# Two of four k tiles of the whole pieces are split in the expert blocks of 64 slots

**Trace summary.** How to read it: one execution, slowest core, us unless ns; L and a number is a source line. 1 busy time by engine, 2 the same in 40 slices (tenths; PEclk the granted TensorE clock), 3 DMA queues, 4 the chain that set the end, 5 groups by cost and what they waited for, 6 DMA issues and landing times.

```text
span 1349.6 us, 17717 instructions
## 1 busy us (share of the span) xinstructions
PE 1304.4 (97%) x6582; PEld 1047.9 (78%) x6586; DVE 1059.4 (78%) x929; ACT 850.9 (63%) x740; POOL 6.5 (0%) x43
## 2 busy tenths in 40 slices
PE   6999999998999999999999999999999999999996
PEld 5989999987877888667888866788876678887664
DVE  5775454456867997889988788998878899987886
ACT  5343333343637676778776677777767787666774
POOL 0000000000000000000000000000000000000000
PEclk9999999999998999999999999999999999999999
DMA  9745555554039998999999899999989999998991
GB/s 327 231 162 176 187 187 187 188 187 153 20 120 394 393 367 315 377 393 394 394 394 393 314 392 394 395 394 394 375 313 395 395 393 394 394 387 314 393 394 54
DMA packets 194222, 419.18 MB, mean 311 GB/s; under 512 B 8544, under 2 KB 40800, under 8 KB 194144
## 3 DMA queue, kind: packets, MB, share of 16 engines
q1 hardware_dynamic: 193136, 415.83, 83.7%
q10 hardware_dynamic: 1008, 2.24, 0.5%
HBM read 416.99 MB, written 1.05 MB: 310 GB/s over the span
## 4 chain that ended last, share of the span: by engine, by line
PE 91%; DVE 6%; issue 2%; ACT 1%; DMA 0%; DVEq 0%; ACTq 0%
PE bank L1361 56%; PE bank L1666 20%; PE bank L1683 6%; DVE low L998 2%; PE bank L1739 2%; PE bank L1697 1%; PE bank L1658 1%; DVE low L826 1%; PE bank L1535 1%; PE bank L1370 1%; PE bank L1745 1%; PE bank L1642 1%; PE bank L1746 1%; PE bank L1556 0%; DVE newton L846 0%
## 5 line engine op out<-in xcount | busy, mean ns | idle before, releaser
L998 DVE TENSOR_TENSOR low<-ring,w_hi 128x2048 fp32r<-128x2048 f32 x312 | 702.3, 2287 | 75.3 <-ACT w_hi L630 74.2
L630 ACT CAST w_hi<-ring 128x2048 fp32r<-128x2048 f32 x312 | 586.5, 1910 | 108.9 <-PE bank L1361 95.0
L1361 PE MATMUL bank<-w_hi,gT_hi 128*128 128x512 f32 x448 | 179.2, 400 | 0.0
L1361 PE MATMUL bank<-low,gT_hi 128*128 128x512 f32 x448 | 176.7, 394 | 0.0
L1361 PE MATMUL bank<-w_hi,gT_lo 128*128 128x512 f32 x448 | 176.6, 394 | 0.0
L1361 PE MATMUL bank<-xT_hi,w_hi 128*128 128x256 f32 (+1 forms) x512 | 143.1, 280 | 0.0
L1361 PE MATMUL bank<-xT_hi,low 128*128 128x256 f32 (+1 forms) x512 | 143.0, 279 | 0.0
L1361 PE MATMUL bank<-xT_lo,w_hi 128*128 128x256 f32 (+1 forms) x512 | 142.9, 279 | 0.0
L826 DVE TENSOR_TENSOR low<-ring,w_hi 128x2048 fp32r<-128x2048 f32 x56 | 126.3, 2287 | 20.3 <-ACT w_hi L546 20.2
L1666 PE MATMUL bank<-w_hi,gT_hi 128*128 128x512 f32 x352 | 141.0, 401 | 0.0
L1666 PE MATMUL bank<-low,gT_hi 128*128 128x512 f32 x352 | 138.7, 394 | 0.0
(11 more groups left out here) (248 smaller groups left out, 1708.5 us busy)
## 6 DMA issues: line engine op xcount, KB each, us to landing
ring<-in_od_exp_wg SPq DMA_DIRECT2D x112, 1024.0 KB, 10.4
ring<-in_od_exp_wu SPq DMA_DIRECT2D x112, 1024.0 KB, 11.2
ring<-in_od_exp_wd SPq DMA_DIRECT2D x112, 1024.0 KB, 11.2
ring<-in_ev_ffn_wg SPq DMA_DIRECT2D x11, 1024.0 KB, 5.2
ring<-in_ev_ffn_wu SPq DMA_DIRECT2D x11, 1024.0 KB, 5.1
ring<-in_ev_ffn_wd SPq DMA_DIRECT2D x11, 1024.0 KB, 4.8
ring<-in_ev_w_in SPq DMA_DIRECT2D x10, 1024.0 KB, 10.4
ring<-in_od_w_qkv SPq DMA_DIRECT2D x5, 1024.0 KB, 5.1
```

The source lines that it names most:

```text
L630: nc.scalar.copy(w_hi[:, (FRONT + i) % SPLITS, :], ring[q % RING][:]).then_inc(hi_ready, 1)
L998: nc.vector.tensor_tensor(low[q % RING][:], ring[q % RING][:], w_hi[:, (FRONT + i) % SPLITS, :].bitcast(F32), ALU.subtract).then_inc(lo_re ...
L1361: ins = mm(dst, fixed, moving, start=start and i == 0, stop=stop and i == 2)
```

**Starting point.**

| what | before |
|---|---|
| median of 3 runs | 1353.22 us (1349.2 to 1353.62) |
| profiled execution, its own time | 1351.32 us |
| its span in the trace | 1349.6 us |
| TensorE (PE) busy | 1304.4 us, 97% |
| weight loads (PEld) busy | 1047.9 us, 78% |
| VectorE (DVE) busy | 1059.4 us, 78% |
| ScalarE (ACT) busy | 850.9 us, 63% |
| HBM read | 416.99 MB, 310 GB/s over the span |

**Task.**

```python
def moe_swiglu(xn, router_w, wg, wu, wd):
    logits = jnp.dot(xf, router_w)
    top_vals, top_idx = lax.top_k(logits, TOP_K)      # TOP_K = 2 of 8 experts
    gates = jax.nn.softmax(top_vals, axis=-1)
    ...
    def expert_block(args):
        xb, e = args
        return (jax.nn.silu(xb @ wg[e]) * (xb @ wu[e])) @ wd[e]
    ...
    y = jnp.zeros((N, D)).at[row_token].add(y_rows * row_gate[:, None])
```

**Modification.** In narrow blocks the six pieces of `WHOLE` are now split for their first two k tiles (half of the columns), which run as two fp32r matmuls each like the other pieces; the last two tiles stay plain fp32. So every piece now takes a slot of `w_hi` and is counted by `hi_ready` and `lo_ready`, and the separate counting of split pieces is gone.

```diff
-SPLIT_AT = {False: tuple(range(EP)), True: tuple(q for q in range(EP) if q not in WHOLE)}
+SPLIT_KT = 2
+def split_columns(narrow, q):
+    return SPLIT_KT * N if narrow and q in WHOLE else PIECE
...
         def expert_hi(b, q, narrow=False):
-            i = SPLIT_AT[narrow].index(q)
-            before = SPLIT_AT[narrow][i - SPLITS] if i >= SPLITS else i - SPLITS
+            c = slice(0, split_columns(narrow, q))
             act.wait_ge(landed[q % RING], land_count(b, q))
-            act.wait_ge(piece_used, count(b, EP, FRONT + before + 1))
-            nc.scalar.copy(w_hi[:, (FRONT + i) % SPLITS, :], ring[q % RING][:]).then_inc(hi_ready, 1)
+            act.wait_ge(piece_used, count(b, EP, FRONT + q - SPLITS + 1))
+            nc.scalar.copy(w_hi[:, (FRONT + q) % SPLITS, c], ring[q % RING][:, c]).then_inc(hi_ready, 1)
...
         def expert_lo(b, q, narrow=False):
-            i = SPLIT_AT[narrow].index(q)
-            dve.wait_ge(hi_ready, split_count(b, narrow, i + 1))
-            nc.vector.tensor_tensor(low[q % RING][:], ring[q % RING][:],
-                                    w_hi[:, (FRONT + i) % SPLITS, :].bitcast(F32), ALU.subtract).then_inc(lo_ready, 1)
+            c = slice(0, split_columns(narrow, q))
+            dve.wait_ge(hi_ready, split_count(b, q + 1))
+            nc.vector.tensor_tensor(low[q % RING][:, c], ring[q % RING][:, c],
+                                    w_hi[:, (FRONT + q) % SPLITS, c].bitcast(F32), ALU.subtract).then_inc(lo_ready, 1)
...
         def expert_in(b, q, k0, dst, narrow):
-            whole = narrow and q in WHOLE
-            if whole:
-                pe.wait_ge(landed[q % RING], land_count(b, q))
-                if q == WHOLE[0]:
-                    pe.wait_ge(gT_whole_ready, count(narrow_place(b), 2, 2))
-            else:
-                at = SPLIT_AT[narrow].index(q)
-                pe.wait_ge(lo_ready, split_count(b, narrow, at + 1))
+            split_kt = split_columns(narrow, q) // N
+            pe.wait_ge(lo_ready, split_count(b, q + 1))
+            if narrow and q == WHOLE[0]:
+                pe.wait_ge(gT_whole_ready, count(narrow_place(b), 2, 2))
             for kk in range(4):
                 k = k0 + kk
-                if whole:
+                if kk >= split_kt:
                     raw = ring[q % RING][:].rearrange("p (k n) -> p k n", k=4)
                     ins = mm(dst[0:HALF, :], gT_whole[:, k, :], raw[:, kk, :], start=False, stop=True,
                              skip_group_check=True)
                     continue
...
                 if narrow:
-                    end = k == KT - 1 or q + 1 in WHOLE and kk == 3
+                    end = k == KT - 1 or kk == split_kt - 1 < 3
                     ins = both_halves(dst[:], w, gT_hi[:, k, :], k == 0, end)
```

More of the change, by code:

```diff
@@ L99 @@
 WHOLE = tuple(expert_pieces(j)[1] + 1 for j in range(EU - 1))
-SPLIT_AT = {False: tuple(range(EP)), True: tuple(q for q in range(EP) if q not in WHOLE)}
-assert len(SPLIT_AT[True]) % SPLITS == 0 and max(WHOLE) < EP - SPLITS
+SPLIT_KT = 2
+def split_columns(narrow, q):
+    return SPLIT_KT * N if narrow and q in WHOLE else PIECE
 def build(nc, x, positions, final_norm_g, ev_norm1_g, ev_w_in, ev_conv_w, ev_ln_g, ev_ln_b,
@@ L376, in count, with split_count @@
         return first * per + c if var is None else var * (step * per) + (first * per + c)
[L378 to L385, removed]
+    def split_count(b, i):
+        return count(b, EP, FRONT + i)
     def narrow_place(b):
@@ L625, in expert_hi @@
         def expert_hi(b, q, narrow=False):
-            i = SPLIT_AT[narrow].index(q)
-            before = SPLIT_AT[narrow][i - SPLITS] if i >= SPLITS else i - SPLITS
+            c = slice(0, split_columns(narrow, q))
             act.wait_ge(landed[q % RING], land_count(b, q))
-            act.wait_ge(piece_used, count(b, EP, FRONT + before + 1))
-            nc.scalar.copy(w_hi[:, (FRONT + i) % SPLITS, :], ring[q % RING][:]).then_inc(hi_ready, 1)
+            act.wait_ge(piece_used, count(b, EP, FRONT + q - SPLITS + 1))
+            nc.scalar.copy(w_hi[:, (FRONT + q) % SPLITS, c], ring[q % RING][:, c]).then_inc(hi_ready, 1)
         def expert_his(b, q0, q1, narrow=False):
-            for q in SPLIT_AT[narrow]:
-                if q0 <= q < q1:
-                    expert_hi(b, q, narrow)
+            for q in range(q0, q1):
+                expert_hi(b, q, narrow)
         norm(2, QKV0)
@@ L995, in expert_lo @@
         def expert_lo(b, q, narrow=False):
-            i = SPLIT_AT[narrow].index(q)
-            dve.wait_ge(hi_ready, split_count(b, narrow, i + 1))
-            nc.vector.tensor_tensor(low[q % RING][:], ring[q % RING][:],
-                                    w_hi[:, (FRONT + i) % SPLITS, :].bitcast(F32), ALU.subtract).then_inc(lo_ready, 1)
+            c = slice(0, split_columns(narrow, q))
+            dve.wait_ge(hi_ready, split_count(b, q + 1))
+            nc.vector.tensor_tensor(low[q % RING][:, c], ring[q % RING][:, c],
+                                    w_hi[:, (FRONT + q) % SPLITS, c].bitcast(F32), ALU.subtract).then_inc(lo_ready, 1)
         def expert_los(b, q0, q1, narrow=False):
-            for q in SPLIT_AT[narrow]:
-                if q0 <= q < q1:
-                    expert_lo(b, q, narrow)
+            for q in range(q0, q1):
+                expert_lo(b, q, narrow)
         norm(2, QKV0 - 1, QKV0)
@@ L1685, in expert_in @@
                     continue
-                w = (hi_of(at, 4)[:, kk, :], lo(FRONT + q, 4)[:, kk, :])
+                w = (hi_of(q, 4)[:, kk, :], lo(FRONT + q, 4)[:, kk, :])
                 if narrow:
-                    end = k == KT - 1 or q + 1 in WHOLE and kk == 3
+                    end = k == KT - 1 or kk == split_kt - 1 < 3
                     ins = both_halves(dst[:], w, gT_hi[:, k, :], k == 0, end)
@@ L1707, in expert_down @@
                 for half in range(2):
-                    w = (hi_of(at, 2)[:, kk, N * half:N * half + N], lo(FRONT + q, 2)[:, kk, N * half:N * half + N])
+                    w = (hi_of(q, 2)[:, kk, N * half:N * half + N], lo(FRONT + q, 2)[:, kk, N * half:N * half + N])
                     first, end = j == 0 and k == 0, j == EU - 1 and k == 3
@@ L1717, in last_down @@
             pe.wait_ge(eT_lo_ready, count(b, EU, EU))
-            at = [SPLIT_AT[narrow].index(expert_pieces(EU - 1)[2] + i) for i in range(2)]
+            last = expert_pieces(EU - 1)[2]
             for half in range(2):
@@ L1721, in last_down @@
                     if half == 0:
-                        pe.wait_ge(lo_ready, split_count(b, narrow, at[i] + 1))
+                        pe.wait_ge(lo_ready, split_count(b, last + i + 1))
                     for kk in range(2):
                         c = slice(N * half, N * half + N)
-                        w = hi_of(at[i], 2)[:, kk, c], lo(FRONT + expert_pieces(EU - 1)[2] + i, 2)[:, kk, c]
+                        w = hi_of(last + i, 2)[:, kk, c], lo(FRONT + last + i, 2)[:, kk, c]
                         k = 2 * i + kk
```

**After the run.** The edit saved 1.2% of the run time.

| what | before | after |
|---|---|---|
| median, first comparison (4 runs each) | 1351.21 us | 1333.84 us (1333.37 to 1336.98) |
| ratio, 95% interval | | 0.9876 [0.9849, 0.9903] |
| median, repeated on one chip (11 and 6 runs) | 1351.11 us | 1337.51 us (1334.8 to 1337.95) |
| ratio, 95% interval | | 0.9886 [0.9846, 0.9926] |
| profiled execution, its own time / span | 1351.32 / 1349.6 us | 1333.81 / 1332.1 us |

The kernel became about 1.2% faster: 17.4 us between the medians of the first comparison, 13.6 us in the repetition. The forecast of 1347 us had the direction, but only a third to a half of the size, and its range ended at 1338 us.

The account below looks back on a forecast made before the run. The prediction took VectorE, nearly as full as TensorE, to bound narrow blocks: about 101 us of work plus 5 us of waits, 106 instead of 107 us. Saving 1 to 2 us a block, about 6 us in all, gave 1347 us, range 1338 to 1358.

Parts of the forecast that it names:

- What TensorE saves at most: Narrow blocks: six pieces each 0.86 us shorter on TensorE, 5.1 us a block and 20.5 us in all.
- VectorE's wait before `e_a` shrinks as TensorE gets earlier: Narrow blocks: VectorE's 7.8 us wait for the fold matmul shrinks as TensorE gets earlier and VectorE later.
- The sum of VectorE's time: Narrow block: VectorE's work of about 101 us plus 5 us of waits makes 106 us instead of 107.
- The idle time left: Narrow block: VectorE's 5.3 us wait on ScalarE's w_hi, mostly at the block's start, stays.
- The added work: Narrow blocks: six half subtractions on VectorE add 6.9 us a block, taking its 93.95 us to about 101.
- the idle time that could go: Narrow block: of VectorE's idle 13 us, all but about 5 us goes as the fold matmul wait shrinks.
- loses most of it at the tail: Narrow block's end: TensorE, up to 5 us ahead, loses most of that; 1 to 2 us saved a block.
- its sign: Block's end before the change: TensorE waits 2.7 us for low and 2.0 us for eT_hi, so it hangs on VectorE.
- The wide blocks do not change: Wide blocks: bound by TensorE, so their time stays as before.
- The strongest way to a slower kernel: Narrow blocks: VectorE keeps all 13 us of waits, each block grows 6.9 us, kernel 1381 us; slower given 0.15.
- The size of a half subtraction: VectorE in narrow blocks: half of a whole subtraction's 2287 ns, about 1.15 us.

Follow-up runs that it names:

- the small subtraction: Against the changed kernel, only VectorE's subtraction for the six pieces is cut to 64 columns, ScalarE's copies keep 1024: 1335.13 us, ratio 0.9893 to the kernel before.

**Why the prediction was wrong in size.**

The main cause of the measured gain: in a narrow block, taken from one gather of tokens to the next, TensorE set the pace (busy for 104.1 of 104.2 us), and its matmuls became 4.7 us shorter. VectorE got 5.6 us more work, but most of that went into a wait of 7.8 us that VectorE had for TensorE's fold matmul before the multiplication into `e_a`, and that shrank to 0.4 us. Only 1.4 us of the 4.7 came back as idle time of TensorE. Each narrow block became 3.1 to 3.8 us shorter, 13.5 us in all; the forecast was 1 to 2 us a block and 6 us in all.

- **What TensorE saves at most: 5.1 us a block, 20.5 in all. Nearly right.** It was 4.7 us: with TensorE's saving alone, and the added VectorE and ScalarE work cut to 64 columns, the block took 99.5 us instead of 104.2, TensorE without a pause.
- **VectorE's wait before `e_a` shrinks as TensorE gets earlier. Right.** It shrinks for either reason: from 7.8 to 3.3 us with the added work alone, where the block stayed at 104.2 us and the kernel at 1348.3 us against 1349.8 us, and from 7.8 to 2.1 us with TensorE's saving alone.
- **The sum of VectorE's time: "about 101 + 5 = 106 us instead of 107". This is the step that failed.** The same sum by the measured terms, from gather to gather, is 95.9 us of work and 5.1 us of idle time, 101.0 us, against 90.3 and 13.9, 104.2 us. The idle time left was sized well (5). Two other terms were not. The added work was put at 6.9 us and raised the busy time by 5.6 us: the subtractions alone add 6.8, but instructions that follow each other without a gap overlap (three subtractions of 2.29 us take 6.69 us, not 6.86), and with the waits gone there are more such pairs. And the idle time that could go was taken as 13 - 5 = 8 us, from a window that cut the block at another place; it was 8.8 us. Work and idle time always add up to the block; a block's change is the small difference of the two terms, and errors of 1.3 and 0.8 us in them count in full: 6.9 - 8 = -1.1 us forecast, 5.6 - 8.8 = -3.2 us measured.
- **TensorE runs ahead and "loses most of it at the tail" of the block. Wrong.** TensorE lost 1.4 us of its 4.7 in the first block. The forecast took waits of 2.7 us for `low` and 2.0 us for `eT_hi` at the old block's end as its sign. The first is idle time of the weight loads, not of the matmuls, which stood still for 2.1 us in that whole window. The second comes after the gather, outside the block as measured here, and it is 2.0 us in every kernel, with little or much VectorE work. With the saving alone these waits are 8.1 us for `low` and 6.9 us for `eT_hi` over all the expert blocks, as before the change (8.3 and 6.9), and yet that kernel's blocks are the shortest.
- **The wide blocks do not change. Right**: three of them took 382.1 us before and 382.2 us after.
- **The strongest way to a slower kernel, VectorE keeping all its waits, 1381 us. Ruled out**: with the added work alone the kernel took 1348.3 us.
- **The range, 1338 to 1358 us. Too narrow below.** It allowed 9 us below the forecast, while the ceiling was 20.5 us below the kernel before, and the forecast's own sum rested on a difference of two large numbers. A range down to about 1331 us, 20 us below, was what the rows supported. By the narrow blocks alone the kernel would have come to 1351.2 - 13.5 = 1337.7 us, at the edge of the range; the further 4 us of the first comparison lie in a part that the forecast did not treat.

The size of a half subtraction was a small miss too: about 1.15 us estimated, 1216 ns measured, against 2280 ns for a whole one, so half the columns cost 53% of the time. The Trainium skill, page "VectorE: DVE Perf Modes", section "The TRN2 errata — SBUF-src ops pay a fixed extra latency per instruction", gives (N + 151) / 0.96 ns for an fp32 tensor_tensor add of N elements: 1224 and 2291 ns; the traces agree within 1%.

With other numbers of tiles split in the same six pieces, the narrow block shows both limits (times in microseconds):

| tiles split | first narrow block | TensorE busy | VectorE busy | VectorE's wait before `e_a` | kernel against before |
|---|---|---|---|---|---|
| 0 (before) | 104.2 us | 104.1 | 90.3 | 7.8 | |
| 1 | 101.8 us | 101.7 | 93.0 | 3.4 | 0.99 [0.9859, 0.9941] |
| 2 (the change) | 101.0 us | 99.6 | 95.9 | 0.4 | 0.9876 [0.9849, 0.9903] |
| 3 | 103.6 us | 98.4 | 99.0 | 0.4 | 1.0009 [0.9997, 1.0021] |

With no or one tile TensorE sets the block's length. With three it waits 4.5 us for VectorE, and two is where they meet: the wait before `e_a` is down to 0.4 us and is no shorter with three. A rule of thirds, in which added work always eats a third of the saving, does not hold: with one tile the block is 2.4 us shorter and TensorE loses nothing. The last row's kernel time also holds at least 3 us of clock falls inside narrow blocks: its second and third narrow block took 105.1 us, at a mean clock of 0.79 near their end, against 103.6 us for the first.

What stays open: the first comparison shows 17.4 us between the medians, the narrow blocks 13.5. In the traces the other 4.1 us lie ahead of the first narrow block, where both kernels do the same. About 2.8 us of them arise between 401 and 412 us, in the router and the matmuls that gather the tokens of block 0. There the clock stayed low for longer in the kernel before: the last 16 of these matmuls took 3.65 instead of 2.04 us (start, us, what; then engines by window from 400 to 420 us, with the clock third from the end). Before:

```profile
408.41 3.65 PE bank L1642 x16
400.00:420.00 20.00, 18.58 (x85) 16.73 (x86) 9.61 (x26) 10.35 (x14) 0.00 (x0) 0.74 1.04 395
```

After:

```profile
406.01 2.04 PE bank L1637 x16
400.00:420.00 20.00, 18.18 (x93) 15.83 (x94) 12.71 (x25) 13.71 (x15) 0.00 (x0) 0.91 1.04 393
```

Of the eight profiled executions only the two with 0.74 there, the kernel before and the one with three tiles, reached the first gather of the table as late as 531.0 us; the six with 0.91 reached it at 526.5 to 529.6 us, the changed kernel itself at 526.9 and 529.6 us. In the repetition the medians differ by 13.6 us. So the 4.1 us are most likely a difference between executions, not anything that the change does; but how often this fall comes in either kernel was not tested, and the other 1.3 us have no cause shown.

**What to carry to other kernels.**

Moving work from a full engine to one that is nearly full can cost little as long as the second one's idle time is a wait for the first: read that wait by its releaser in the block concerned (here 7.8 us for the fold matmul), subtract the added work, and take the saving in full until the wait is used up; past that the added work counts against it. In this kernel the rule errs by 1 us or more to the careful side, since VectorE's other waits shrank too. With one tile it leaves 7.8 - 2.7 = 5.1 us, and the whole 2.4 us arrived. With two it gives 7.8 - 5.6 = 2.2 us, and 3.2 us were measured. With three it gives 7.8 - 8.7 = -0.9 us, and the first block was still 0.6 us shorter than before; against two tiles 3.1 us more work made it 2.6 us longer. Do this sum within one block with edges set by the work itself, such as from gather to gather, and put the range between "all of the ceiling" and "none of it" when the two engines end within a few per cent of each other. Where executions differ by as much as the change, compare such blocks between the traces before the medians.

**What the runs showed of the hardware.**

A plain fp32 matmul of 512 columns with 64 stationary columns leaves two records in the trace, about 0.45 us from start to start, so 0.895 us for a k tile (3.58 / 4), against 0.468 us for the two fp32r matmuls that replace it (1.87 / 4). One fp32r matmul is thus about a quarter of a plain one. The Trainium skill, page "FP8 and Floating Point Precision", section "TensorE Precision Notes", says that true FP32 takes four passes through the array; the trace agrees, 0.895 / 0.234 = 3.8.

The granted clock can fall after the pause of 2.0 us in which TensorE, having gathered, waits for `eT_hi`. That pause stood at the end of every narrow block with a successor, in every kernel. Engines by window in the changed kernel, after the gathers of blocks 3 and 5:

```profile
860.00:866.00 6.00, 4.24 (x18) 3.48 (x19) 5.02 (x5) 3.35 (x3) 0.00 (x0) 1.00 1.05 387
```

```profile
1088.00:1094.00 6.00, 4.36 (x12) 3.47 (x13) 4.90 (x5) 2.05 (x2) 0.00 (x0) 0.72 1.05 389
```

The same pause, and the clock stayed full (2.4 GHz) once and fell the other time, to a mean of 0.72 in the window, a mixture of the two levels of 2.4 and 1.2 GHz. Where it fell, the wide block that followed took 128.5 us, where it did not, 126.9 us: 1.6 us a fall. Within the second window the matmuls started 0.23 us apart at 1090 us, 0.43 us apart from 1091 to 1093 us, where the clock was 0.50 (1.2 GHz), and 0.23 us apart again from 1094 us on. The clock fell in one of three places before the change and after it, in two of three with the saving alone, and in three of three with the small subtraction. That is part of why those two kernels (TensorE's saving without the added VectorE work) are no faster by their medians, though their narrow blocks are shorter by 1.4 us; whether they provoke the fall, or met it by chance, was not tested. Inside narrow blocks the clock fell only with three tiles split, where TensorE pauses for up to 1.8 us near the end of a block; after the changed kernel's pause of 1.4 us at that place it stayed full. The Trainium skill, page "TensorE: Matmul & The Clock Gate", section "Part 1: The HAM clock gate", says that recent activity sets this gate and that the same kernel comes out differently from run to run; the runs agree, as the mean granted clock over whole executions of the changed kernel was 0.994 in three of the first four and 0.991 in one.
